# Attention with selection and softmax interleaved, modulation rows summed by matmuls, and the first gather behind the boundary

## The chip, the cores and the metric

One core of one Trainium2 chip runs the whole layer in one launch. The metric is the device time of that core in microseconds, lower is better.

## What is computed

One decoder layer on 512 tokens of width 1024. The reference, cut to what this change touches:

```python
mod = silu(c) @ w_ada + b_ada                 # six rows of 1024
sh1, sc1, gt1, sh2, sc2, gt2 = split(mod, 6)
u = x * (1 + sc1) + sh1
p = u @ w_in                                   # feeds the RWKV-7 and the attention heads
# attention: rmsnorm, index scores, the 128 best causal keys per query, softmax with ALiBi over them
score = sum_h iw[q, h] * relu(iq[q, h] . ik[s])
sel = top_k(where(causal, score, -1e30), 128)
o = softmax(logits[sel] - slope * dist) @ c_lat[sel] @ w_uv
x = layernorm(alpha * x + (1 + gt1) * (concat(rwkv, attention) @ w_out))
u = x * (1 + sc2) + sh2
x = layernorm(alpha * x + (1 + gt2) * MoE(u))  # top 4 of 32 experts, clamped SwiGLU
```

## The kernel before, in words

`build` calls seven stages in turn: `project`, `attend`, `prepare`, `scan`, `route`, `experts`, `finish`. Each is a block of five instruction streams (TensorE, ScalarE, VectorE, GpSimd, SyncE), written out by hand with semaphores, and all engines meet at its end. The order of the work is the order of the code; there is no scheduler. A DMA is issued by the queue of the engine in whose stream it stands.

- `project` (L143): SyncE loads `w_ada` in 16 pieces of 512 KB through a ring of 8, with the four slabs of x among them (L219, L226), then column groups of `w_in`. VectorE multiplies each piece by its column of silu(c) and adds it up (L334). TensorE sums over partitions with 32 products of one column (L250). ScalarE rounds `w_in` to its high part (L280), makes `uT` (L289, L292), and TensorE multiplies in three passes (L264).
- `attend` (L354): `w_q_up` and `idx_w_q` products (L453), their copies by ScalarE (L540), index products per query tile i and head (L462), relu by ScalarE (L546), weighted addition on VectorE (L614). Selection takes 16 rounds: `max` finds the eight best of a row (L621), `match_replace` marks them (L626), for the tiles 1, 2 and 3 (256, 384 and 512 columns) in turn; tile 0 needs none. Then L631 and L636 make a bias of it. TensorE meanwhile sums the later `w_ada` columns, eight pieces each for gate1/shift2 and scale2/gate2, with 32 equal columns of silu(c) as `c_wide` (L480), and spreads the eight rows of 512 with products of one row (L487); ScalarE copies them to `modb` (L555). Last come 32 units (tile, head), tile by tile from 0: logits (L499), their maximum on VectorE (L646, L649), exponential (L564), four or fewer transposes (L507) and a copy (L572), product with the latent (L516), a copy on VectorE (L655), product with `w_uv` (L524), division (L656, L662). TensorE runs them three units deep: logits of u, transposes of u-1, product of u-2, output of u-3. SyncE loads the `w_ada` pieces as their ring of four comes free, `w_out`, and then writes 56 blocks of zeros to the unused rows of `y_dram` (L424), for which the stage's end waits.
- `prepare` (L666): decay, key norm and bonus of the RWKV heads, mostly VectorE (L777 is a reciprocal of 3.35 us, four times); ScalarE's exponentials (L751 to L754) for g of 2 and 3 wait for VectorE's scaling of g-2.
- `scan` (L806): delta rule in chunks, all engines; VectorE first waits for `w_out`.
- `route` (L1133): output projection, layer norm, router, ranks of tokens within experts. SyncE stores `u2`, loads the first expert's `w_dn` (L1210) and then twelve bias transfers (L1212 to L1219). GpSimd gathers the first expert's 128 rows of `u2` by index into `modb` (L1330), as soon as `ids_first` is there (L1471).
- `experts` (L1474): 35 blocks in a fixed order, TensorE bound. The first starts with transposes of the gathered rows (`turn_x_big`, L1663), their copy (L1852), and in `gate_first` four bias products of one row (L1792), then the products with weights (L1691). VectorE works out where every token goes (L1999 on); SyncE needs its result for the next expert's weights.

## Time and profile before

| what | value |
|---|---|
| runs of the kernel before | 1799.94, 1800.84, 1807.91 us; median 1800.84 |
| profiled execution | 1805.17 us, span 1803.4 us |
| busy share of the span | TensorE 89%, VectorE 33%, ScalarE 14%, GpSimd 7% |
| mean granted TensorE clock | 0.933 of full |
| stages, first instructions at | attend 152.05, prepare 333.47, scan 392.91, route 565.62, experts 667.22 us |

Times within the trace count from the span's start. A timeline row gives an instruction's start, its duration, and in brackets how long its engine had been idle and what released it. Merged rows (xN) give the stretch from the first start to the last end. In a window's row each engine has its busy time and count of instructions, then come the TensorE clock that was granted (1.00 is 2.4 GHz, 0.50 is 1.2 GHz), the share of DMA time and GB/s.

### The profile page before, as it was taken

The numbers are of one execution on the slowest core, as the hardware profiler recorded it, in microseconds if no ns is written. First come the engines' busy times: TensorE is split into PE (matmuls) and PEld (weight loads), VectorE is DVE, ScalarE is ACT, GpSimd is POOL, SyncE is SP. The second block draws the span as 40 slices with busy tenths as digits, with TensorE's granted clock in tenths as the row PEclk, the third lists the DMA queues.
The fourth block names the chain that finished last, engine by engine and source line by source line (L and its number), as shares of the span: only waits on it lengthen the run. The fifth ranks groups of instructions, "written<-read, shape, count | busy, mean of one in ns | idle before, by whom it ended". The sixth has DMA issues, their size and how long they took to land. (4 is left out here: it accounts for less than half of the span.)

```text
span 1803.4 us, 22324 instructions
## 1 busy us (share of the span) xinstructions
PE 1602.3 (89%) x9049; PEld 793.4 (44%) x9049; DVE 589.9 (33%) x1206; ACT 252.0 (14%) x477; POOL 125.1 (7%) x115
## 2 busy tenths in 40 slices
PE   2998879528888959999989999999999999999994
PEld 2784227327775534334323334444444444334331
DVE  5224866394445756202111211021021021112114
ACT  1322325413322110000000000000000000000000
POOL 1340000001110000000000000000000000000003
PEclk9998859759978969999999999999999999999998
DMA  8223189300004347998899799999999999998896
GB/s 334 69 67 129 70 342 211 83 35 3 3 3 147 132 163 241 408 413 323 352 412 413 314 397 413 424 415 402 418 377 373 420 375 370 423 406 349 360 386 263
DMA packets 98142, 506.67 MB, mean 281 GB/s; under 512 B 12487, under 2 KB 22388, under 8 KB 46388
## 3 DMA queue, kind: packets, MB, share of 16 engines
q1 hardware_dynamic: 80566, 466.65, 66.2%
q0 software_dynamic: 5808, 20.45, 3.2%
q10 hardware_dynamic: 11664, 18.12, 2.8%
q8 instruction: 73, 1.20, 0.3%
q14 instruction: 31, 0.25, 0.0%
HBM read 472.94 MB, written 32.24 MB: 280 GB/s over the span
## 5 line engine op out<-in xcount | busy, mean ns | idle before, releaser
L1691 PE MATMUL ps_big<-w_gu_raw,xT_big 128*128 128x512 f32 x704 | 310.5, 598 | 0.1
L1696 PE MATMUL ps_small<-w_gu_raw,xT_small 128*64 128x512 f32 x1088 | 242.3, 596 | 3.5 <-DMA w_gu_raw<-w_gu_dram 3.5
L1691 PEld LDWEIGHTS ps_big<-w_gu_raw,xT_big 128*128 128x128 f32 x704 | 132.4, 191 | 164.4 <-issue 162.5
L1702 PE MATMUL ps_y<-w_out_sb,hT_big 128*128 128x512 f32 x352 | 156.3, 597 | 0.0
L1696 PEld LDWEIGHTS ps_small<-w_gu_raw,xT_small 128*64 128x64 f32 x1088 | 74.6, 137 | 149.6 <-issue 138.3
L1709 PE MATMUL ps_y<-w_out_sb,hT_small 128*64 128x512 f32 x544 | 122.4, 602 | 2.3 <-DMA w_out_sb<-w_dn_dram 2.2
L1935 DVE COPY hT_small<-ps_small 128x512 f32<-128x512 f32 x17 | 11.8, 691 | 289.6 <-PE ps_small L1686 289.6
L1696 PE MATMUL ps_big<-w_gu_raw,xT_big 128*64 128x512 f32 x448 | 99.7, 596 | 0.9 <-DMA w_gu_raw<-w_gu_dram 0.9
L1702 PEld LDWEIGHTS ps_y<-w_out_sb,hT_big 128*128 128x128 f32 x352 | 65.1, 190 | 78.0 <-issue 77.7
L1956 DVE TENSOR_SCALAR cat_tm<-ps_small 128x512 f32<-128x512 f32 x17 | 11.8, 692 | 255.9 <-PE ps_small L1696 255.9
L1862 ACT ACTIVATE cat_tm<-cat_tm 128x1024 f32<-128x1024 f32 (+1 forms) x18 | 16.0, 891 | 556.6 <-DVE cat_tm L1943 556.6
L1709 PEld LDWEIGHTS ps_y<-w_out_sb,hT_small 128*64 128x64 f32 x544 | 37.7, 138 | 79.3 <-issue 73.9
L1858 ACT COPY hT_big<-ps_big 128x1024 f32<-128x1024 f32 (+1 forms) x18 | 15.2, 847 | 306.0 <-PE ps_big L1679 297.9
L1696 PEld LDWEIGHTS ps_big<-w_gu_raw,xT_big 128*64 128x64 f32 x448 | 30.7, 137 | 60.7 <-issue 56.8
L264 PE MATMUL project_bank<-uT_high,w_in_high 128*128 128x512 f32 (+1 forms) x144 | 57.1, 397 | 0.0
L264 PE MATMUL project_bank<-uT_low,w_in_high 128*128 128x512 f32 (+1 forms) x144 | 56.8, 394 | 0.0
L264 PE MATMUL project_bank<-uT_high,w_in_low 128*128 128x512 f32 (+1 forms) x144 | 56.8, 394 | 0.0
L1969 DVE TENSOR_TENSOR modb<-ps_y,modb 128x1024 f32<-128x1024 f32 x11 | 13.5, 1225 | 131.4 <-PE ps_y L1702 131.4
L1049 POOL TENSOR_TENSOR LV<-ABT,consts_sb 128x256 f32<-128x256 f32 x40 | 29.1, 727 | 370.2 <-ACT ABT L1022 324.1
L1709 PE MATMUL ps_y<-w_out_sb,hT_big 128*64 128x512 f32 x224 | 53.3, 616 | 0.7 <-DMA w_out_sb<-w_dn_dram 0.5
L314 POOL TENSOR_TENSOR w_in_low<-w_in_sb,w_in_high 128x1024 fp32r<-128x1024 f32 (+1 forms) x18 | 46.8, 2602 | 95.7 <-ACT w_in_high L280 95.7
L1626 POOL DMA_INDIRECT modb<-u_dram,ids x14 | 13.1, 939 | 488.9 <-PE ps_big L1663 488.9
(399 smaller groups left out, 1982.4 us busy)
## 6 DMA issues: line engine op xcount, KB each, us to landing
w_gu_raw<-w_gu_dram SPq DMA_DIRECT2D x256, 1024.0 KB, 12.8
w_out_sb<-w_dn_dram SPq DMA_DIRECT2D x128, 1024.0 KB, 13.4
w_out_sb<-w_ada_dram SPq DMA_DIRECT2D x16, 1024.0 KB, 8.6
y_dram<-cat_tm SPq DMA_DIRECT2D x56, 256.0 KB, 4.8
w_out_sb<-w_ada_dram SPq DMA_DIRECT2D x16, 512.0 KB, 10.5
y_dram<-modb ACTq DMA_DIRECT2D x11, 512.0 KB, 7.8
w_in_sb<-w_in_dram ACTq DMA_DIRECT2D x5, 1024.0 KB, 5.1
y_dram<-y_small ACTq DMA_DIRECT2D x34, 128.0 KB, 7.1
```

The source lines that it names most:

```text
L264: last = pe.matmul(ps_p[j % 4][0:m, :], w[:, j % 2, c, 0:m], u[:, c, :], start=(c == 0 and w is wh and u is uh), stop=(c == KC - 1 and w i ...
L314: pool.tensor_tensor(wl[:, j % 2, :, 0:m], win[:, j // GT % WBUF, :, (j % GT) * P:(j % GT) * P + m], wh[:, j % 2, :, 0:m].bitcast(F32), AL ...
L1049: pool.tensor_tensor(LV[h][:, :, :], ABT[h][:, :, :], bc(sh.const(f"lev{n}"), NT), ALU.mult).then_inc(pool_step[h], 1)
L1626: pool.indirect_dma_start(sh.modb[0:32 * t, 0:D], None, sh.u2_dram, bass.IndirectOffsetOnAxis(ap=at[0:32 * t, row // P:row // P + 1], axis ...
L1691: last = pe.matmul(ps[:, q, :], xT[:, n, :], wg[n][:, q * 512:(q + 1) * 512], start=False, stop=(n == NG - 1))
L1696: last = pe.matmul(ps[HB * (q % 2):HB * (q % 2) + HB, q // 2, :], xT[:, n, 0:HB], wg[n][:, q * 512:(q + 1) * 512], start=False, stop=(n == ...
L1702: last = pe.matmul(ps_y[:, q, :], hT[:, (2 * n + k) * P:(2 * n + k + 1) * P], wd[:, n, k, q * 512:(q + 1) * 512], start=False, stop=(n == ...
L1709: last = pe.matmul(ps_y[HB * q:HB * q + HB, 0, :], hT[:, at * HB:(at + 1) * HB], wd[:, n, k, q * 512:(q + 1) * 512], start=False, stop=(n ...
L1858: act.copy(hT_b[:, 0:2 * t * P], hT_b_ps[:, 0:2 * t * P]).then_inc(hb_ready, 1)
L1862: act.activation(sg_b[:, 0:256 * t], gt_b[:, 0:256 * t], ACT.Sigmoid, scale=SWIGLU_ALPHA).then_inc(sgb_ready, 1)
L1935: v.tensor_copy(hT_s[:, :], hT_s_ps).then_inc(hs_ready, 1)
L1969: v.tensor_tensor(y_b, ps_y[:, :, :].rearrange("p q n -> p (q n)"), gate2, ALU.mult).then_inc(yb_ready, 1)
```

## The change

Projection: each `w_ada` piece is multiplied on TensorE by `c_wide` into four strips of 32 partitions, and the result is copied, turned by four transposes and picked up by VectorE. The later modulation columns are cut in two halves: gate1/shift2 within attention (pieces 0 to 7), scale2/gate2 in preparation (pieces 8 to 15), with `load_rows` issued in three stages; `w_out` is loaded in preparation. The zero blocks are written in the scan. In attention, tile 3 is scored first, the index products come ahead of the query products, and VectorE's stream carries selection rounds of one tile between additions or logits of others; ScalarE takes the `o_lat` copy, and division is done once for eight heads. The units run in tile order 0, 3, 2, 1. In routing, bias transfers come ahead of `w_dn`, one piece of the output projection ahead of the first gate, and the first gather moves to the experts' stage, with the bias products ahead of its transposes.

The core of the diff:

```diff
--- before.py
+++ after.py
...
+        def load_rows(eng, n):
+            g, c = divmod(n, KC)
+            if n >= 4:
+                eng.wait_ge(sh.rows_used, n - 3)
+            eng.dma_start(sh.rows_ring[:, n % 4, :], io["w_ada"][0, c * P:(c + 1) * P, 2 * D * (g + 1):2 * D * (g + 2)]).then_inc(sh.rows_in[n % 4], 16)
...
             for n in range(N_G):
                 ada_piece(n)
-                if n % 4 == 3:
+                if n % 4 == 1:
...
             for g in range(1, WBUF):
                 win_group(sp, g)
+            sp.wait_ge(ada_used, N_G)
+            for n in range(4):
+                sh.load_rows(sp, n)
...
+            pe.wait_ge(c_ready, 2)
+            pe.wait_ge(bias_in, 16)
+            for q in range(4):
+                pe.matmul(ps_part[32 * q:32 * q + 32, :], sh.const("ones")[0:1, 0:32], bias_row[:, q * 512:(q + 1) * 512], start=True, stop=False)
+            for n in range(N_G):
+                pe.wait_ge(ada_in[n % RING], 16 * (n // RING + 1))
+                for k in range(2):
+                    q = 2 * (n % 2) + k
+                    last = pe.matmul(ps_part[32 * q:32 * q + 32, :], sh.c_wide[:, n // 2, :], ada[:, n % RING, k * 512:(k + 1) * 512],
+                                     start=False, stop=(n // 2 == KC - 1))
+                last.then_inc(ada_used, 1)
...
+            act.wait_ge(ada_used, N_G)
+            act.copy(mod_part, ps_part[:, :]).then_inc(part_taken, 1)
             high(0)
             high(1)
-            act.wait_ge(mod1_ready, 1)
+            act.wait_ge(mod1_ready, 2)
...
-            for k in range(N_G):
-                v.wait_ge(ada_in[k % RING], 16 * (k // RING + 1))
-                if k >= 2:
-                    v.wait_ge(ada_used, k - 1)
-                a = acc0[:, (k % 2) * HALF:(k % 2 + 1) * HALF]
-                v.scalar_tensor_tensor(a, ada[:, k % RING, :], c_act[:, k // 2:k // 2 + 1], a, ALU.mult, ALU.add).then_inc(ada_used, 1)
...
+    ORDER = (0, 3, 2, 1)
+    UNITS = [(i, h) for i in ORDER for h in range(HEADS)]
+    ROUNDS = TOPK // 8
...
+        q_steps = [("q", 0), ("q", 1)] + [("a", h) for h in range(4)] + [("q", 2), ("q", 3)] + [("a", h) for h in range(4, 8)]
...
-            for n in range(2 * KC):
-                g, c = divmod(n, KC)
-                if n >= 4:
-                    sp.wait_ge(ada_used, n - 3)
-                sp.dma_start(ada[:, n % 4, :], io["w_ada"][0, c * P:(c + 1) * P, 2 * D * (g + 1):2 * D * (g + 2)]).then_inc(ada_in[n % 4], 16)
-            sp.wait_ge(ada_used, 2 * KC)
-            sp.dma_start(sh.w_out[:, :, :], io["w_out"][0].rearrange("(c p) n -> p c n", p=P)).then_inc(sh.w_out_in, 16)
-            sp.wait_ge(zeros_ready, 1)
-            for at in UNWRITTEN:
-                sp.dma_start(sh.y_dram[at:at + C, :].rearrange("p (a n) -> p a n", a=2), zeros).then_inc(y_zeroed, 16)
-            sp.wait_ge(y_zeroed, 16 * len(UNWRITTEN))
+            for n in range(4, KC + 4):
+                sh.load_rows(sp, n)
+            sp.wait_ge(aw_in, 64)
...
+            def rows_piece(n):
+                pe.wait_ge(sh.rows_in[n % 4], 16 * (n // 4 + 1))
+                for q in range(4):
+                    last = pe.matmul(bank[5][32 * q:32 * q + 32, :], sh.c_wide[:, n, :], sh.rows_ring[:, n % 4, q * 512:(q + 1) * 512], start=False, stop=(n == KC - 1))
+                last.then_inc(sh.rows_used, 1)
...
+            for n in range(2):
+                rows_piece(n)
+            pe.wait_ge(rinv_ready, 1)
+            pe.matmul(bank[1][:, :], ones[0:1, :], root[0:1, 0, :], start=True, stop=True).then_inc(spread_done, 1)
+            pe.matmul(bank[7][:, :], ones[32:33, :], root[32:33, 0, :], start=True, stop=True).then_inc(spread_done, 1)
...
+            for n in range(HEADS, len(idx_units)):
+                index_scores(n)
+                step = n - HEADS
+                if step < len(q_steps):
+                    kind, x = q_steps[step]
+                    b = bank[step % 2]
+                    if step >= 2:
+                        pe.wait_ge(q_copied, step - 1)
+                    if kind == "q":
+                        pe.matmul(b[:, :], wq[:, 0, x * P:(x + 1) * P], q_lat[:, 0, :], start=True, stop=False)
+                        pe.matmul(b[:, :], wq[:, 1, x * P:(x + 1) * P], q_lat[:, 1, :], start=False, stop=True).then_inc(q_done, 1)
+                    else:
+                        pe.matmul(b[:, :], wuk[half(x), x // 2, :], qT[half(x), x // 2, :], start=True, stop=True).then_inc(q_done, 1)
+                if step >= 10:
+                    rows_piece(step - 8)
...
+                if u >= 2:
+                    w = u - 2
+                    act.wait_ge(pv_done, w + 1)
+                    if w >= 2:
+                        act.wait_ge(o_done, w - 1)
+                    act.copy(o_lat[:, w % 2, :], bank[4 + w % 2][:, 0:P]).then_inc(olat_ready, 1)
...
+            v.wait_ge(rooted, 2)
+            v.reciprocal(root[0:64, 0, :], root[0:64, 0, :]).then_inc(rinv_ready, 1)
+            v.wait_ge(spread_done, 1)
             for n in range(2):
-                v.wait_ge(rooted, n + 1)
...
+            def choose(i, r):
+                k = (i + 1) * P
+                if r:
+                    v.wait_ge(replaced[i], r)
+                v.max(best[:, i, :], score[:, i, 0:k]).then_inc(found_max[i], 1)
+                v.wait_ge(found_max[i], r + 1)
+                v.match_replace(score[:, i, 0:k], best[:, i, :], score[:, i, 0:k], TAKEN).then_inc(replaced[i], 1)
...
+            def divide(t):
+                sums = slice(t * HEADS, (t + 1) * HEADS)
+                v.wait_ge(o_done, (t + 1) * HEADS)
+                v.reciprocal(stat[:, 3, sums], stat[:, 2, sums]).then_inc(rsum_ready, 1)
+                v.wait_ge(rsum_ready, t + 1)
+                v.tensor_tensor(sh.cat[:, ORDER[t], D_GROUP:2 * D_GROUP].rearrange("p (h c) -> p h c", c=C),
+                                bank[6 + t % 2][:, :].rearrange("p (h c) -> p h c", c=C),
...
+            for n in range(HEADS):
+                add_index(n)
+            make_bias(0)
+            v.wait_ge(score_added, HEADS)
+            for r in range(ROUNDS):
+                choose(3, r)
+                add_index(HEADS + r)
+            make_bias(3)
...
-            for r in range(TOPK // 8):
-                for i in range(1, NT):
-                    k = (i + 1) * P
-                    if r:
-                        v.wait_ge(top_step, steps - NT + 2)
-                    v.max(best[:, i, :], score[:, i, 0:k]).then_inc(top_step, 1)
-                    steps += 1
-                for i in range(1, NT):
-                    k = (i + 1) * P
-                    v.wait_ge(top_step, steps - NT + 2)
-                    v.match_replace(score[:, i, 0:k], best[:, i, :], score[:, i, 0:k], TAKEN).then_inc(top_step, 1)
-                    steps += 1
-            v.wait_ge(top_step, steps)
-            for i in range(1, NT):
...
+            for r in range(ROUNDS):
+                choose(2, r)
+                if r >= 2:
+                    logits(r - 2)
+            make_bias(2)
+            for r in range(ROUNDS):
+                choose(1, r)
+                if r < 15 and r % 3 != 2:
+                    logits(14 + r - r // 3)
+            make_bias(1)
+            for u in range(3 * HEADS, 4 * HEADS):
+                logits(u)
+            divide(3)
 
...
+            for n in range(KC + 4, 2 * KC):
+                sh.load_rows(sp, n)
+            sp.wait_ge(sh.rows_used, 2 * KC)
+            sp.dma_start(sh.w_out[:, :, :], io["w_out"][0].rearrange("(c p) n -> p c n", p=P)).then_inc(sh.w_out_in, 16)
...
+            for c in range(KC):
+                n = KC + c
+                pe.wait_ge(sh.rows_in[n % 4], 16 * (n // 4 + 1))
+                for q in range(4):
+                    last = pe.matmul(bank[0][32 * q:32 * q + 32, :], sh.c_wide[:, c, :], sh.rows_ring[:, n % 4, q * 512:(q + 1) * 512], start=False, stop=(c == KC - 1))
+                last.then_inc(sh.rows_used, 1)
...
+                if g == 1:
+                    act.wait_ge(sh.rows_used, 2 * KC)
+                    act.copy(rows_part[:, :], bank[0][:, :]).then_inc(rows_taken, 1)
+            for q in range(4):
+                act.wait_ge(rows_spread, q + 1)
+                act.copy(sh.modb[:, (4 + q) * 512:(5 + q) * 512], bank[2 + q % 2][:, :]).then_inc(rows_copied, 1)
...
+            for at in UNWRITTEN:
+                sp.dma_start(sh.y_dram[at:at + C, :], zeros[:, :]).then_inc(y_zeroed, 16)
...
-            for n in range(KC // 2):
-                sp.dma_start(wd[:, n, :, :], io["w_dn"][0, 0].rearrange("(c p a) n -> p c a n", p=P, a=2)[:, n, :, :]).then_inc(sh.w_dn_in[n], 16)
...
+            for n in range(KC // 2):
+                sp.dma_start(wd[:, n, :, :], io["w_dn"][0, 0].rearrange("(c p a) n -> p c a n", p=P, a=2)[:, n, :, :]).then_inc(sh.w_dn_in[n], 16)
...
             attended(0, 0)
+            attended(0, 1)
             pe.wait_ge(gn_in, 64)
             gate(0)
-            attended(0, 1)
             attended(1, 0)
+            attended(1, 1)
             gate(1)
-            attended(1, 1)
+            attended(2, 0)
             turn_scan(0)
...
-        @block.gpsimd
-        def _(pool):
-            for k in range(2):
-                pool.wait_ge(u2_stored[k], 16 * NT // 2)
-            pool.wait_ge(ids_first_ready, 1)
-            pool.indirect_dma_start(sh.modb[:, 0:D], None, sh.u2_dram, bass.IndirectOffsetOnAxis(ap=sh.ids_first[:, 0:1], axis=0)).then_inc(sh.xb_in, 16)
...
+            pool.indirect_dma_start(x_b, None, sh.u2_dram, bass.IndirectOffsetOnAxis(ap=sh.ids_first[:, 0:1], axis=0)).then_inc(xb_in, 16)
...
-                    if q == 2:
-                        pe.wait_ge(xb_ready, 1)
                     pe.matmul(ps_b[:, q, :], sh.const("ones")[0:1, :], sh.bias_raw[0:1, q * 512:(q + 1) * 512], start=True, stop=False)
+                pe.wait_ge(xb_in, 16)
+                for c in range(KC):
+                    last = pe.transpose(xT_first_ps[:, c, :], x_b[:, c * P:(c + 1) * P], ident)
+                last.then_inc(xb_turned, 1)
+                pe.wait_ge(xb_ready, 1)
...
-            turn_x_big(0, BIG[0][1])
...
-            x_big(0, BIG[0][1])
+            act.wait_ge(xb_turned, 1)
+            act.copy(xT_b[:, :, :], xT_first_ps).then_inc(xb_ready, 1)
```

Where the order of the instructions moves, first VectorE in attention. L614 and L649 are the additions, MAX and MATCH_REPLACE the selection, L684 and L687 the logits' maximum and its negation. Before, the end of the additions and the first rounds:

```order
L614 SCALAR_TENSOR_TENSOR score<-relu,iw_tm,score 128x256 x8
L614 SCALAR_TENSOR_TENSOR score<-relu,iw_tm,score 128x384 x8
L614 SCALAR_TENSOR_TENSOR score<-relu,iw_tm,score 128x512 x8
L621 MAX best<-score 128x8 x3
L626 MATCH_REPLACE score<-best,score 128x256
L626 MATCH_REPLACE score<-best,score 128x384
L626 MATCH_REPLACE score<-best,score 128x512
```

Now, around the end of tile 3's rounds:

```order
L655 MAX best<-score 128x8
L657 MATCH_REPLACE score<-best,score 128x512
L649 SCALAR_TENSOR_TENSOR score<-relu,iw_tm,score 128x256
L663 TENSOR_SCALAR score<-score 128x512
L665 SCALAR_TENSOR_TENSOR score<-consts_sb,score 128x512
L655 MAX best<-score 128x8
L657 MATCH_REPLACE score<-best,score 128x384
L655 MAX best<-score 128x8
L657 MATCH_REPLACE score<-best,score 128x384
L655 MAX best<-score 128x8
L657 MATCH_REPLACE score<-best,score 128x384
L684 ISA relu,softmax_stats<-attend_bank,score 128x128
```

The three tiles' maxima no longer stand side by side: each replacement follows its own maximum, and the first logits follow the third round of tile 2.

TensorE in attention, from the first index product of 384 columns (L454 index, L504 and L505 query, L507 the product with `w_uk`, L446 a `w_ada` piece). Now:

```order
L454 MATMUL attend_bank<-ik,cat_tm 128x384
L504 MATMUL attend_bank<-q_lat,w_q_up_sb 128x512
L505 MATMUL attend_bank<-q_lat,w_q_up_sb 128x512
L454 MATMUL attend_bank<-ik,cat_tm 128x384
L504 MATMUL attend_bank<-q_lat,w_q_up_sb 128x512
L505 MATMUL attend_bank<-q_lat,w_q_up_sb 128x512
L454 MATMUL attend_bank<-ik,cat_tm 128x384
L507 MATMUL attend_bank<-qT,w_uk_sb 128x512
```

Before, the same products in one piece each:

```order
L453 MATMUL attend_bank<-q_lat,w_q_up_sb 128x512 x8
L453 MATMUL attend_bank<-q_lat,idx_w_q_sb 128x512 x8
L462 MATMUL attend_bank<-ik,q_abs 128x256 x8
L462 MATMUL attend_bank<-ik,q_abs 128x384 x8
L462 MATMUL attend_bank<-ik,q_abs 128x512 x8
L468 MATMUL attend_bank<-qT,w_uk_sb 128x512 x8
L475 MATMUL attend_bank<-modb,consts_sb 32x512 x8
L480 MATMUL attend_bank<-w_out_sb,c_wide 32x512 x64
L487 MATMUL attend_bank<-q_lat,consts_sb 128x512 x8
```

The query products and six of the `w_ada` pieces have moved between the later index products, eight pieces have left the stage.

GpSimd at the boundary from routing to the experts (the branch is the boundary). Before:

```order
L1325 UNCONDITIONAL_BRANCH
L1330 DMA modb<-u_dram,ids_first 128x1024
L1135 UNCONDITIONAL_BRANCH
L1620 UNCONDITIONAL_BRANCH
L1636 MEMSET fence 1x5
```

Now:

```order
L1697 UNCONDITIONAL_BRANCH
L1713 DMA modb<-u_dram,ids_first 128x1024
L1714 MEMSET fence 1x5
L1716 TENSOR_TENSOR fence<-fence 1x1
```

The gather stands behind the boundary, and routing holds no instruction of GpSimd.

## Rows read from the trace of the kernel before

**Rows 1.** Timeline, projection: start us, us, engine line op out<-in xcount [idle before <-releaser]
```profile
28.63 5.02 DVE L334 SCALAR_TENSOR_TENSOR pT<-w_out_sb,c_act,pT 128x1024 f32<-128x1024 f32 x4 [1.19 <-DMA w_out_sb<-w_ada_dram]
...
36.36 1.99 ACT L280 CAST w_in_high<-w_in_sb 128x1024 fp32r<-128x1024 f32 x2 [29.09 <-DMA w_in_sb<-w_in_dram]
...
42.55 0.78 ACT L289 ACTIVATE cat_tm<-project_bank,mod 128x512 f32<-128x512 f32 x1 [4.20 <-DVE mod L340]
```

**Rows 2.** Timeline, the front of attention
```profile
157.91 6.56 DVE L583 RECIPROCAL roots<-roots 128x512 f32<-128x512 f32 x2 [3.33 <-ACT roots L532]
...
167.61 8.88 PE L453 MATMUL attend_bank<-q_lat,w_q_up_sb 128*128 128x512 f32 x16
...
185.28 17.22 DVE L614 SCALAR_TENSOR_TENSOR score<-relu,iw_tm,score 128x256 f32<-128x256 f32 x24 [10.07 <-ACT relu L546]
```

**Rows 3.** Timeline, VectorE, softmax units and next stage
```profile
264.41 0.29 DVE L646 CUSTOM_DVE_ANT_0 relu<-attend_bank,score 128x128 f32<-128x128 f32 x1 [11.76 <-PE attend_bank L499]
...
322.45 0.28 DVE L662 TENSOR_SCALAR cat_tm<-attend_bank,softmax_stats 128x64 f32<-128x64 f32 x1 [0.28 <-PE attend_bank L524]
...
333.52 1.67 DVE L760 TENSOR_SCALAR pT<-pT,cols 128x512 f32<-128x512 f32 x4 [10.79 <-PEq L358]
```

**Rows 4.** Timeline, SyncE's queue
```profile
252.33 77.00 SPq L424 DMA_DIRECT2D y_dram<-cat_tm  x56
```

**Rows 5.** Groups by form, VectorE, 185 to 333 us
```profile
L626 DVE MATCH_REPLACE8 score<-best,score 128x512 f32<-128x512 f32 x16 | 10.8, 674 | 0.0
...
L621 DVE MAX8 best<-score 128x8 f32<-128x384 f32 x16 | 8.7, 541 | 0.0
...
L621 DVE MAX8 best<-score 128x8 f32<-128x256 f32 x16 | 6.7, 417 | 0.0
```

**Rows 6.** Timeline, VectorE's logits, first of each size and the last
```profile
273.93 0.42 DVE L646 CUSTOM_DVE_ANT_0 relu<-attend_bank,score 128x256 f32<-128x256 f32 x1
...
285.73 0.56 DVE L646 CUSTOM_DVE_ANT_0 relu<-attend_bank,score 128x384 f32<-128x384 f32 x1 [0.33 <-PE attend_bank L499]
...
300.71 0.69 DVE L646 CUSTOM_DVE_ANT_0 relu<-attend_bank,score 128x512 f32<-128x512 f32 x1 [0.54 <-PE attend_bank L499]
...
317.06 0.69 DVE L646 CUSTOM_DVE_ANT_0 relu<-attend_bank,score 128x512 f32<-128x512 f32 x1 [0.54 <-PE attend_bank L499]
...
317.79 0.15 DVE L649 TENSOR_SCALAR softmax_stats<-softmax_stats 128x1 f32<-128x1 f32 x1
```

**Rows 7.** Windows of 8 us with all engines; one w_ada piece from the timeline
```profile
256.00:264.00 8.00, 6.72 (x13) 2.51 (x11) 0.00 (x0) 3.82 (x7) 0.00 (x0) 0.50 1.01 384
...
304.00:312.00 8.00, 8.00 (x51) 5.92 (x51) 4.63 (x21) 4.83 (x12) 0.00 (x0) 1.00 0.96 208
...
440.00:448.00 8.00, 5.32 (x103) 5.05 (x99) 4.59 (x11) 0.98 (x3) 1.45 (x2) 0.57 0.01 2
...
249.91 1.94 PE L480 MATMUL attend_bank<-w_out_sb,c_wide 128*32 128x512 f32 x8 [0.48 <-DMA w_out_sb<-w_ada_dram]
```

**Rows 8.** Timeline, preparation and the scan's first step behind w_out
```profile
361.84 1.86 PE L725 MATMUL prepare_bank<-consts_sb,rk_prod 128*128 128x2 f32 x8 [2.25 <-DVE rk_prod L772]
...
385.17 0.63 ACT L751 ACTIVATE decays<-cum 128x512 f32<-128x512 f32 x1 [23.33 <-DVE pT L793]
...
398.95 0.42 DVE L1070 TENSOR_TENSOR ARB<-scan_bank,consts_sb 128x256 f32<-128x256 f32 x1 [0.41 <-ACT ABT L1022]
```

**Rows 9.** Timeline, the boundary from routing to the experts
```profile
659.37 0.16 DVE L1471 CAST ids_first<-route_mix 128x1 int32<-128x1 f32 x1 [1.09 <-PE route_mix L1322]
...
660.41 1.12 POOL L1330 DMA_INDIRECT modb<-u_dram,ids_first  x1 [118.26 <-DVEq L1135]
...
667.22 0.09 POOL L1636 MEMSET fence<- 1x5 f32 x1 [5.69 <-POOLq L1135]
...
669.12 7.19 PE L1792 MATMUL ps_big<-cat_tm,consts_sb 1*128 1x512 f32 x8
...
676.24 5.50 PE L1691 MATMUL ps_big<-w_gu_raw,xT_big 128*128 128x512 f32 x8
```

More of the change, by code:

```diff
@@ L246, in _ @@
                 last.then_inc(x_turned, 1)
-                if c == 1:
-                    pe.wait_ge(acc_done, 1)
-                    for k in range(2 * KC):
-                        last = pe.matmul(ps_mod[:, k:k + 1], acc0[:, k * P:(k + 1) * P], sh.const("ones")[:, 0:1], start=True, stop=True)
+                if c == 0:
+                    pe.wait_ge(part_taken, 1)
+                    for k in range(4):
+                        last = pe.transpose(ps_mod[:, k * P:(k + 1) * P], mod_part[:, k * P:(k + 1) * P], ident)
                     last.then_inc(mod1_summed, 1)
-            pe.wait_ge(mod1_ready, 1)
+            pe.wait_ge(mod1_ready, 2)
             for j in range(COL_TILES):
@@ L354, in attend @@
 def attend(nc, io, sh):
-    UNITS = [(i, h) for i in range(NT) for h in range(HEADS)]
+    ORDER = (0, 3, 2, 1)
+    UNITS = [(i, h) for i in ORDER for h in range(HEADS)]
+    ROUNDS = TOPK // 8
     SCALE = C ** -0.5
@@ new lines, in _ @@
+            pe.matmul(bank[7][:, :], ones[32:33, :], root[32:33, 0, :], start=True, stop=True).then_inc(spread_done, 1)
+            pe.wait_ge(aw_in, 64)
+            pe.wait_ge(lat_ready, 2)
+            for n in range(NPAIR):
+                if n == 1:
+                    pe.wait_ge(lat_ready, 3)
+                if n >= 2:
+                    pe.wait_ge(iq_copied, n - 1)
+                for k in range(2):
+                    last = pe.matmul(bank[6 + n % 2][:, :], wi[:, k, n * P:(n + 1) * P], q_lat[:, k, :], start=(k == 0), stop=(k == 1))
+                last.then_inc(iq_done, 1)
@@ L482, in _ @@
[L482 to L491 removed]
+            pe.wait_ge(iq_copied, NPAIR)
@@ new lines, in logits @@
+            def logits(u):
+                i, h = UNITS[u]
+                k = (i + 1) * P
+                v.wait_ge(l_done, u + 1)
+                if u >= 2:
+                    v.wait_ge(prob_ready, u - 1)
+                if h == 0:
+                    v.wait_ge(bias_ready, u // HEADS + 1)
+                v.tensor_tensor_reduce(logit[:, u % 2, 0:k], bank[u % 2][:, 0:k], score[:, i, 0:k], SLOPES[h], TAKEN,
+                                       ALU.add, ALU.max, stat[:, 0, u:u + 1]).then_inc(l_ready, 1)
+                v.wait_ge(l_ready, u + 1)
+                v.tensor_scalar(stat[:, 1, u:u + 1], stat[:, 0, u:u + 1], -1.0, None, ALU.mult).then_inc(nmax_ready, 1)
+                if u >= HEADS + 4 and u % HEADS == 4:
+                    divide(u // HEADS - 1)
```

242 lines of the change are left out of this document (105 added, 137 removed).

## The prediction

> **What bounds the kernel now.** The program runs seven stages one behind the other; every engine waits at each boundary, so I read the trace stage by stage. The page's busy shares (TensorE 89%) are an average in which the expert stage, some 1,100 us long, hides the front. That stage is TensorE at work without a break, and no product of it changes: what comes before it decides.
>
> The timeline of the projection stage comes first. VectorE sums the sixteen pieces of `w_ada` until 33.65 us, thirty-two small products turn that into columns, and ScalarE makes its first `uT` tile at 42.55, though its two casts of `w_in` were done at 38.35 [rows 1].
>
> In attention the reader is to see VectorE in three long stretches: additions from 185.28, the selection until 250, and after an idle wait of 11.76 us the 32 softmax units from 264.41 to 322.7 [rows 2, 3]. TensorE and ScalarE have little to do while VectorE selects, and VectorE waits for them in the units. The next stage starts at 333.52, 10.8 us behind the last unit [rows 3]: SyncE is still issuing 56 stores of zeros, 77.0 us long [rows 4]. Last comes the boundary to the experts. Routing's last instruction ends at 659.5 and nothing runs until 667.22, the end of the first gather; then the bias products of one row take 7.2 us, and the first product with weights is at 676.24 [rows 9].
>
> **The change part by part.**
>
> *Projection: 4.1 us less.* The sixteen updates on VectorE (20 us) and 32 column products (6.8) go; TensorE adds each piece as it lands. The fourth slab of x now comes ahead of the last piece. Five slabs took 5.02 + 1.19 = 6.2 us [rows 1], so that piece lands 1.25 later, near 33.7. Its products cost at most 1.94, the time of a piece at the lower clock [rows 7]; a copy of 0.6, four transposes and two small VectorE operations make the columns by 38.0. ScalarE's casts end at 38.35, so the first tile is at 38.4, not 42.55. The price of such a piece with two column groups is bounded by 0.9 and 3.9 (one or two rows' worth); I take 1.94. Four early rows of `w_ada` (4 MB) load behind `w_in`, under 100 us of products.
>
> *Attention, its front: 6.2 us less.* One reciprocal over 64 partitions stands for two of 6.56 us together, 3.3 less [rows 2]. Ahead of the root's spread TensorE now has bias rows and two `w_ada` pieces, 1.94 each [rows 7], and the spread itself: about 6.7 us, of which some 0.9 hides under the reciprocal. The query products (16 passes, 8.88 us [rows 2]) no longer stand before the index products. So 3.3 + 8.9 less, 5.8 more, and 0.2 for copies: the first addition starts at 179.1 instead of 185.28. Bounds: 3 and 9 us.
>
> *Attention, the middle.* The 24 additions cost 17.2 as now [rows 2]. A selection round on one tile is a maximum and a replacement, equally long, plus 0.08, less 0.07 that overlaps: 1.36 at 512 columns, 1.09 at 384, 0.83 at 256 [rows 5]. Sixteen rounds of each: 21.8 + 17.4 + 13.3 = 52.5, against 47.5 for the three tiles together now; the 5.0 more is the wait between a pair that nothing covers. Between them stand logits of 24 units. One of 512 takes 0.69 and its negation begins 0.73 behind the start, so 0.80 in all [rows 6]; 384 gives 0.67, 128 gives 0.40. That is 8 x 0.80 + 8 x 0.67 + 8 x 0.40 = 15.0. Output copies go to ScalarE, and division is done once for eight heads, 0.8 each time: 1.6. Four biases: 3.1.
>
> Stalls I count apart. Eight spreads kept VectorE idle 11.76 us [rows 3]; four remain, 5.9, of which 4.6 lie under the bias and three selection rounds: 1.3. Units of 512 columns are paced by TensorE, busy 8.00 of 8.00 us, at (317.06 - 300.71)/7 = 2.34 each [rows 6, 7]; six lie in rounds of 1.89, so 2.7 too much, and TensorE's lead covers 0.7: 2.0. Before them TensorE has one-row products and units of 128 with long gaps, so I expect it at 1.2 GHz when the big units begin: 3.0. Together 6.3.
>
> *Attention, its end.* Eight units of 256 columns remain without selection at (285.73 - 273.93)/8 = 1.48 [rows 6], seven of them 10.4, and 4.0 for the last one's way through the engines: 14.4. Sum from 179.1: 17.2 + 52.5 + 15.0 + 1.6 + 3.1 + 6.3 + 14.4 = 110.1, end 289.2. The 56 stores are no longer in this stage, so the next starts at 289.5 instead of 333.5: **44.0 us less**. Bounds 32 and 52.
>
> *Preparation: 0.5 us more.* Eight pieces (1.94 each) follow the bonus products; four have to load. The bonus products end 30.2 us into the stage [rows 8], the last piece by about 47.9, ScalarE's copy right behind. Its next exponential comes at 51.7 as it is, after 23.33 us of idling [rows 8]: 3 us of cover. Four copies at the stage's end queue behind the last exponentials, 0.5 beyond VectorE. `w_out`, 4 MB behind the last piece, needs some 12 us, to about 60; the scan's VectorE waits for it ahead of its row at 65.4 [rows 8]. If either cover fails, VectorE waits with it; bounds 0 and 8 more.
>
> *Scan: nothing.* The 56 stores (77.0 us [rows 4]) run under 173 us in which no large transfer runs. SyncE queues nothing behind them but its own end. GpSimd's added clearing is done before its first scan step. Bounds 0 and +3.
>
> *Routing: nothing.* `attended(0, 1)` before `gate(0)` gives VectorE the gate 2 to 3 us later, but TensorE's work is the same and it never pauses there. Bounds -1 and +2.
>
> *Boundary: 5.7 us less.* With no gather issued in routing, I read the 7.7 us as that gather's landing, so the stage ends near 659.9. Bias transfers are ahead of the 4 MB of `w_dn` and have landed. The bias products run 660.2 to 667.4 while the gather (issued at 661, behind the same traffic, in by 667) flies; transposes 1.9, copy 1.0; first weights at 670.5 instead of 676.24 [rows 9]. SyncE's expert loads and the placement chain on VectorE start as much earlier. Bounds 0 and 8.
>
> **Sum:** 4.1 + 44.0 - 0.5 + 5.7 = 53.3 us. The profiled execution took 1805.2, which gives 1751.9; it stood 4.3 above the median of 1800.8 (the three runs span 8 us), so against the median it is 1747.5, and I forecast **1748 us**.
>
> **The rivals.**
>
> *The clock stays low (slower).* TensorE's granted clock is 1.00 (2.4 GHz) with dense work from 304 us, but 0.50 (1.2 GHz) through one-row products that fill 6.72 of 8 us, and 0.57 in a scan window with 5.32 busy [rows 7]. The interleaving spreads small products over VectorE's rounds. If TensorE ran at 1.2 GHz from the first selection round to the end, units 8 to 31 would cost 45.5 more (their own time again), less the 5 counted, and its 29 us of work in the first sixteen rounds would double, with 22 us not covered: 63 us more, 1811, 0.6% slower. It turns from gain to loss when over 85% of that stretch runs low. Against it: a TensorE that is late has no gaps. The Trainium skill, TensorE: Matmul & The Clock Gate, section HAM oscillation, says that waits between short groups of matmuls send the engine back to half rate each time, with every group beginning cold; by that rule the time would be this rival's 1811. The trace agrees only for the scan. 4%.
>
> *Half of that:* low clock and exposed waits only in the rounds with units, 15 us more: 1763. For it, the spacing in the scan; 15%.
>
> *The boundary waits for SyncE's transfers, not for the gather.* All traffic there also ended within a microsecond of 667, so the trace cannot tell. Then the gather is only issued at 666, and the 5.7 are gone: 1754. 12%.
>
> *The covers in preparation fail,* `w_ada` rows coming late: 8 us, 1756. 5%.
>
> **How the numbers follow.** The forecast has 64%. Attention's bounds alone put it between 1740 and 1760. The range must take in the half-clock case with some spread, so **1735 to 1772**; about 6% lie below, 12% above. A measurement of this kernel can tell about 0.5% (9 us) from no change: faster needs a time below 1792. Forecast and the last three rivals all are, save tails of 4%; the clock rival gives slower. Faster 0.93, same 0.03, slower 0.04.
>
> **What would show it.** First `uT` tile at 38.4. First addition near 27 us into attention; selection pairs of 1.36, 1.09 and 0.83; attention 137 to 138 us long instead of 181.5, with no idle end. Clock 1.00 from the tenth round of the second tile on; near 0.50 there is the rival. Preparation 59.9 us. At the experts' boundary no idle of 7.7 us, and the bias products before the gather lands. I am wrong if attention takes over 150 us, or if the boundary still idles.

## The result and the profile after

The changed kernel takes **1748.1 us** (median of four runs, 1745.4 to 1752.5) against 1801.6 for the kernel before in the same rounds: ratio 0.9699, 95% interval 0.9666 to 0.9732. Forecast were 1748, within 1735 to 1772. A second set gave 1750.6 against 1804.0, ratio 0.9696 (0.9667 to 0.9724). The profiled execution took 1752.5 (span 1750.7).

The total hides errors that cancel. By stage, from the first instructions of each:

| stretch | before, us | after, us | difference | forecast |
|---|---|---|---|---|
| start to attention | 152.1 | 147.7 | -4.4 | -4.1 |
| attention | 181.4 | 131.6 | -49.8 | -44.0 |
| preparation | 59.4 | 63.1 | +3.7 | +0.5 |
| scan | 172.8 | 179.8 | +7.0 | 0 |
| routing | 93.9 | 94.1 | +0.2 | 0 |
| routing's end to first weights | 16.7 | 10.7 | -6.0 | -5.7 |
| first weights to the end | 1127.2 | 1123.8 | -3.4 | 0 |

The timeline of the projection, changed kernel (columns as in the rows before):

```profile
33.56 1.05 PE L260 MATMUL project_bank<-w_out_sb,c_wide 128*32 128x512 f32 x4 [0.20 <-DMA w_out_sb<-w_ada_dram]
36.24 1.99 ACT L304 CAST w_in_high<-w_in_sb 128x1024 fp32r<-128x1024 f32 x2 [0.99 <-DMA w_in_sb<-w_in_dram]
38.13 0.77 ACT L315 ACTIVATE cat_tm<-project_bank,mod 128x512 f32<-128x512 f32 x1
```

The last piece is multiplied at 33.56, and the first `uT` tile has no idle time ahead of it: it follows ScalarE's casts at 38.13, as forecast (38.4; 42.55 before [rows 1]). In attention:

```profile
152.22 3.34 DVE L621 RECIPROCAL roots<-roots 64x512 f32<-64x512 f32 x1 [0.34 <-ACT roots L561]
...
155.62 3.53 PE L446 MATMUL attend_bank<-w_out_sb,c_wide 128*32 128x512 f32 x16
...
173.16 6.75 DVE L649 SCALAR_TENSOR_TENSOR score<-relu,iw_tm,score 128x512 f32<-128x512 f32 x8 [1.40 <-ACT relu L572]
...
232.95 0.69 DVE L684 CUSTOM_DVE_ANT_0 relu<-attend_bank,score 128x512 f32<-128x512 f32 x1 [0.61 <-PE attend_bank L526]
...
263.68 0.42 DVE L684 CUSTOM_DVE_ANT_0 relu<-attend_bank,score 128x256 f32<-128x256 f32 x1 [0.17 <-DVE score L665]
...
266.99 0.42 DVE L684 CUSTOM_DVE_ANT_0 relu<-attend_bank,score 128x256 f32<-128x256 f32 x1 [2.10 <-PE attend_bank L526]
...
278.07 0.20 DVE L670 RECIPROCAL softmax_stats<-softmax_stats 128x8 f32<-128x8 f32 x1 [3.15 <-PE attend_bank L551]
...
279.32 1.68 DVE L836 TENSOR_SCALAR pT<-pT,cols 128x512 f32<-128x512 f32 x4 [0.33 <-PEq L377]
```

The first addition comes 25.5 us into the stage (33.2 before). From there to the last bias at 263.5 VectorE stands still for only 1.6 us in four waits, of which 0.61 is the longest; only behind the selection does it wait for TensorE again. The next stage starts 0.33 us behind the last division, not 10.8 [rows 3]. The windows of the same stretch (columns as in [rows 7]) show TensorE's clock:

```profile
206.00:214.00 8.00, 4.31 (x12) 1.81 (x12) 7.72 (x20) 4.39 (x7) 0.00 (x0) 0.76 0.96 400
214.00:222.00 8.00, 5.82 (x24) 5.21 (x25) 7.65 (x32) 3.57 (x17) 0.00 (x0) 0.50 0.01 3
222.00:230.00 8.00, 7.33 (x37) 5.07 (x36) 7.66 (x31) 4.23 (x18) 0.00 (x0) 0.89 0.00 0
230.00:238.00 8.00, 8.00 (x53) 6.17 (x53) 6.75 (x21) 5.14 (x16) 0.00 (x0) 1.00 0.01 2
```

It is at 1.2 GHz from 210.1 to 223.8, while TensorE has spreads and units of 128 columns with gaps, and at 2.4 GHz again when the first product of 512 columns starts at 225.17. From 230 on TensorE is busy all the time and VectorE most of it. The boundary to the experts, timeline:

```profile
616.09 0.16 DVE L1547 CAST ids_first<-route_mix 128x1 int32<-128x1 f32 x1 [1.09 <-PE route_mix L1405]
...
616.55 7.16 PE L1868 MATMUL ps_big<-cat_tm,consts_sb 1*128 1x512 f32 x8 [0.50 <-PEq L1218]
...
617.24 1.77 POOL L1713 DMA_INDIRECT modb<-u_dram,ids_first  x1 [118.57 <-POOLq L1218]
...
623.80 1.97 PE L1871 MATMUL ps_small<-consts_sb,modb 128*128 128x128 f32 x8
626.93 5.18 PE L1769 MATMUL ps_big<-w_gu_raw,xT_big 128*128 128x512 f32 x8 [1.16 <-ACT xT_big L1965]
```

The bias products run while the gather flies, and the transposes follow them with no wait: the products end at 623.71 and the gather lands at 623.76, so neither holds up the other. Then the scan, which I had as unchanged. Its windows by head pair (from one `ABT` copy to the next), of before and then of the changed kernel:

```profile
398.45:436.71 38.26, 31.85 (x856) 29.52 (x853) 18.60 (x45) 11.88 (x30) 7.27 (x10) 0.94 0.08 31
436.71:477.16 40.45, 33.30 (x875) 30.69 (x870) 19.31 (x48) 11.87 (x29) 7.27 (x10) 0.92 0.01 3
```

```profile
347.92:389.72 41.80, 33.09 (x856) 30.27 (x853) 19.48 (x46) 11.86 (x29) 7.64 (x10) 0.89 0.94 215
389.72:437.14 47.42, 38.71 (x874) 35.74 (x868) 19.41 (x48) 11.86 (x30) 7.26 (x10) 0.80 0.68 147
```

and, from its timeline, SyncE's stores and one of five gaps of TensorE in these two pairs for which the profile names no releaser:

```profile
349.33 71.25 SPq L962 DMA_DIRECT2D y_dram<-zero_rows  x56
...
413.34 0.91 PE L1013 MATMUL scan_bank<-T,LV 64*64 64x64 f32 x23 [2.10 <-issue]
```

With the DMA at 0.94 busy TensorE stood still 4.7 us in all "for nothing that the profile shows" (0.49, 0.60, 0.57, 0.93 and 2.10), and its clock was lower, 0.89 and 0.80 instead of 0.94 and 0.92. The kernel before had no such gap in its scan.

The places of the gaps tell what TensorE waits for. Here are two more of them, and the line of the DMA view from 342 to 425 us for the queue that carries its instructions (packets, MB, share of the DMA time):

```profile
363.21 0.50 PE L1024 MATMUL scan_bank<-TT,Z 64*64 64x64 f32 x9 [0.49 <-issue]
...
368.08 0.50 PE L1024 MATMUL scan_bank<-TT,Z 64*64 64x64 f32 x9 [0.60 <-issue]
```

```profile
q8 instruction: 12, 0.20, 0.9%
```

From one gap's end to the next TensorE starts 256, 256, 256 and 1280 instructions (products and weight loads), always a multiple of 256. Over all profiles of this case the scans have 35 such gaps, and each ends 1.3 to 1.6 us behind the end of a 16 KB packet of q8. So TensorE stands still because its next instructions have not arrived. They also come later: the second to sixth packet of the scan start 41 to 107 instructions ahead of the place where TensorE would run out in the changed kernel, and 201 to 249 ahead in the kernel before. That they queue behind the stores is the likely reason, but no run here shows it directly.

### The profile page after: what moved, and what is told of

It reads as the page before. It is cut to its first block and busy times, and to the rows that moved or that the text cites. A ratio compares the mean times of both kernels' runs of the same rounds, so it can differ in the third digit from the quotient of the medians.

```text
span 1750.7 us, 22267 instructions
## 1 busy us (share of the span) xinstructions
PE 1611.2 (92%) x9097; PEld 788.2 (45%) x9097; DVE 554.5 (32%) x1099; ACT 257.5 (15%) x510; POOL 127.2 (7%) x116
## 5 line engine op out<-in xcount | busy, mean ns | idle before, releaser
L1769 PEld LDWEIGHTS ps_big<-w_gu_raw,xT_big 128*128 128x128 f32 x704 | 132.4, 191 | 163.9 <-issue 160.7
L2024 DVE TENSOR_SCALAR cat_tm<-ps_big 128x1024 f32<-128x1024 f32 (+1 forms) x18 | 18.3, 1017 | 84.1 <-PE ps_big L1769 63.7
```

Of the source, the lines that this page charges most:

```text
L1769: last = pe.matmul(ps[:, q, :], xT[:, n, :], wg[n][:, q * 512:(q + 1) * 512], start=False, stop=(n == NG - 1))
L2024: v.tensor_scalar(gt.rearrange("p (q n) -> p q n", q=t), halves[:, :, :, 0], LIMIT, None, ALU.min).then_inc(gtb_ready, 1)
```

## The experiments

Lengths of stages are from the one profiled execution of each kernel, times are medians.

**Zero stores, twice as many** (a spare tensor takes the second 56):

```diff
             for at in UNWRITTEN:
                 sp.dma_start(sh.y_dram[at:at + C, :], zeros[:, :]).then_inc(y_zeroed, 16)
+            for at in UNWRITTEN:
+                sp.dma_start(sh.spare_dram[at:at + C, :], zeros[:, :]).then_inc(y_zeroed, 16)
...
```

> The changed kernel with 56 more stores of the same zeros, to a spare tensor in device memory, right behind the 56 of the scan. Theory A (the stores lengthen the scan, because TensorE stalls with no releaser while they are in flight: 179.8 us instead of 172.7): the scan takes 185 to 189 us and the whole 6 to 9 us more than the changed kernel. Rival B (the 7 us are a chance of the granted clock in one execution): the scan stays between 172 and 180 us and the whole within 2 us of the changed kernel.

The scan took 178.4 us, the whole 1754.4 (ratio 0.9743, 0.9711 to 0.9774). Gaps without a releaser were 5.4 us (4.7 in the changed kernel), one of them in the third pair, where stores now run as well; yet that pair took 40.6 us against 41.7 without them. The cost in the scan doesn't double with the stores: there theory A fell, and B's range was met. The whole leans the other way: its median is 6.3 us above the changed kernel's 1748.1, where A had 6 to 9 and B at most 2; but the intervals of the two kernels overlap, and the profiled execution was the fastest of its four (1745.9). So this run decides between neither, and the next ones have to.

**Zero stores, one in flight:**

```diff
-            for at in UNWRITTEN:
+            for n, at in enumerate(UNWRITTEN):
+                if n:
+                    sp.wait_ge(y_zeroed, 16 * n)
...
```

> The changed kernel with each zero store issued only when the one before it has landed, so that one is in flight instead of about four. Theory A: the stalls without a releaser go, the scan takes 173 to 176 us, the last store lands before the scan ends, the whole is 4 to 7 us below the changed kernel. Rival B (chance of the clock) and rival C (any store in flight stalls TensorE, whatever their number): no gain, scan of 178 to 184 us.

The gaps went (0.2 us in all), but a store took 3.0 us from issue to issue: SyncE was at it for 168.8 us, and the last pair lasted 48.7 us. The other engines were done at 510.8, the last store landed at 516.8 and the next stage started at 518.6, 7.8 us behind the engines, where the changed kernel has 1.6. Scan 181.2, whole 1747.1 (0.9653 to 0.9747): no gain is shown, but not for the rivals' reasons; the forecast that the last store lands in time was wrong.

**Zero stores, two in flight**, with a semaphore for even and one for odd ones:

```diff
+            for n, at in enumerate(UNWRITTEN):
+                if n >= 2:
+                    sp.wait_ge(y_zeroed[n % 2], 16 * (n // 2))
...
```

> The changed kernel with two zero stores in flight instead of about four (each waits for the one two places ahead). Singly they took 3.0 us each and the last landed at the scan's very end, which then waited for them. Theory (many stores in flight stall TensorE without a releaser; one by one they didn't, but came too late): stores of 1.5 to 1.8 us, all landed before the last quarter of the scan, stalls without a releaser under 1 us in all, scan of 174 to 178 us, whole 1 to 5 us below the changed kernel. Rival (the granted clock alone sets the scan's length): stalls go as well, but the scan stays at 178 to 181 us.

> The changed kernel with two zero stores in flight, timed in more rounds. Theory (many stores in flight cost the scan some 5 us): scan of 174 to 176 us again, whole 2 to 6 us below the changed kernel of the same rounds. Rival (174.2 us was a chance of the clock): scan of 178 us or more, whole within 1 us.

Windows by head pair, first two of the first of these runs, and its stores:

```profile
346.47:388.88 42.41, 36.53 (x854) 33.48 (x852) 19.29 (x46) 11.86 (x30) 7.40 (x10) 0.78 0.69 164
388.88:431.24 42.36, 35.26 (x877) 32.44 (x872) 19.32 (x48) 11.85 (x29) 7.26 (x10) 0.85 0.74 164
```

```profile
347.65 93.31 SPq L964 DMA_DIRECT2D y_dram<-zero_rows  x56
```

A store takes 1.7 us, the gaps are 0.31 us in all (none in the second run), and the scan took 174.2 and 174.4 us in the two runs, as the theory says; the rival had 178 or more. TensorE's packets of instructions came 71 to 211 instructions ahead in the second run, where the changed kernel had 41 to 107. The whole was 1746.9, and in the longer comparison 1746.6 (0.9653 to 0.9717) beside 1750.6 of the changed kernel (0.9667 to 0.9724): the 4 us are within the noise of whole runs, so the gain is seen in the stage alone.

**Zero stores back in attention**, behind the `w_ada` transfers, the zeros written by GpSimd:

```diff
             for n in range(4, KC + 4):
                 sh.load_rows(sp, n)
+            sp.wait_ge(zeros_ready, 1)
+            for at in UNWRITTEN:
+                sp.dma_start(sh.y_dram[at:at + C, :].rearrange("p (a n) -> p a n", a=2), zeros).then_inc(y_zeroed, 16)
+            sp.wait_ge(y_zeroed, 16 * len(UNWRITTEN))
...
```

> The changed kernel with the 56 zero stores in attention again, behind its w_ada transfers, with the stage's end waiting for them; the scan has none. Theory (the stores cost the scan about 7 us): attention 8 to 14 us longer (its end waits for SyncE), scan 172 to 175 us, whole +2 to +8 us. Rival (the stores cost the scan nothing, its 180 us are the clock's): scan 178 us or more, whole +9 to +15 us.

Its timeline:

```profile
206.33 73.62 SPq L440 DMA_DIRECT2D y_dram<-cat_tm  x56
```

```profile
284.16 1.68 DVE L847 TENSOR_SCALAR pT<-pT,cols 128x512 f32<-128x512 f32 x4 [4.91 <-PEq L377]
```

SyncE issued them from 206, earlier than I had reckoned, so attention's end waits 4.9 us, not 8 to 14: stage 136.1 us, 4.5 more. The scan took 175.0, 4.8 less and not the rival's 178. Whole 1752.5 (0.9692 to 0.9760), which overlaps the changed kernel's interval.

**The kernel before with its stores moved to the scan**, nothing else (in `attend` of before lines L422 to L425 out, in `scan` the lines of the change in).

> The kernel before with its 56 zero stores moved from attention to the scan, nothing else. Theory: attention ends with VectorE's last division, 10 to 11 us earlier; the scan takes 4 to 8 us more than 172.8; whole 2 to 7 us below the kernel before. Rival (the stores are free in the scan): whole 10 to 11 us below.

The median is 1806.0 us over ten executions; one of them took 3431.6 us and is not in the ratio, the other nine lie between 1788.9 and 1808.2. The ratio is 0.9997 (0.9969 to 1.0025), which is anything from 5.6 us less to 4.5 us more: no gain is shown, the rival's 10 to 11 us are excluded, and the theory's 2 to 7 are not all. Attention was 11.0 us shorter as forecast, but the scan took 181.0 (+8.2), preparation 61.5 (+2.1), and routing with the boundary 3.7 more in this execution. Moving the stores alone is no gain that can be told, since the scan gives back most of what attention saves.

**The gather back in routing:**

```diff
+        @block.gpsimd
+        def _(pool):
+            for k in range(2):
+                pool.wait_ge(u2_stored[k], 16 * NT // 2)
+            pool.wait_ge(ids_first_ready, 1)
+            pool.indirect_dma_start(sh.modb[:, 0:D], None, sh.u2_dram, bass.IndirectOffsetOnAxis(ap=sh.ids_first[:, 0:1], axis=0)).then_inc(sh.xb_in, 16)
...
```

> The changed kernel with the first expert's gather issued in the routing stage again, nothing else changed. Theory (the stage's end waits for the gather's landing): all engines idle 6 to 8 us at the boundary, the first product with weights comes 4 to 6 us later behind the routing's last VectorE instruction than in the changed kernel (10.8 us there), whole +4 to +6 us. Rival (the boundary waited for SyncE's transfers, which now are issued in another order): no idle, no difference in the whole.

Timeline at its boundary:

```profile
616.86 1.12 POOL L1413 DMA_INDIRECT modb<-u_dram,ids_first  x1 [118.32 <-DVEq L1218]
...
623.22 7.16 PE L1874 MATMUL ps_big<-cat_tm,consts_sb 1*128 1x512 f32 x8 [7.44 <-PEq L1218]
```

The idle time is back, 7.2 us, with the bias transfers ahead of `w_dn` all the same. First weights 17.4 us behind routing's end instead of 10.7; whole 1758.3 (0.9723 to 0.9787), 10 above the changed kernel's 1748.1, of which the boundary is 6.8. Both are more than the theory's 4 to 6; why the whole lost another 3 us stays open. The gather landed at 622.85 and the next stage's first product starts at 623.22. The rival, that the boundary waits for SyncE's transfers, is out.

**The bias transfers behind `w_dn` again**, the gather as changed (the loop over `n` of `w_dn` moved ahead of the loop over `at`).

> The changed kernel with the twelve bias transfers behind the four of w_dn again, the gather still behind the boundary. Theory (the order is what lets the bias products start at the boundary): they wait 2 to 5 us for their bias, first weights 1 to 4 us later, whole +1 to +4 us. Rival (the bias would have landed anyway, or the gather's landing decides): first weights within 0.5 us of the changed kernel.

```profile
622.93 7.19 PE L1868 MATMUL ps_big<-cat_tm,consts_sb 1*128 1x512 f32 x8 [6.37 <-DMA modb<-b_dn_dram]
630.05 1.97 PE L1871 MATMUL ps_small<-consts_sb,modb 128*128 128x128 f32 x8
```

The bias products wait 6.4 us for a bias transfer, longer than the 2 to 5 I expected; first weights at 16.4 us, 5.7 later than in the changed kernel and as late as before (16.7). Whole 1755.6 (0.9687 to 0.9784), an interval that overlaps the changed kernel's. So at the boundary neither half of this edit is worth anything without the other.

**All units behind the selection:**

```diff
             for r in range(ROUNDS):
                 choose(2, r)
-                if r >= 2:
-                    logits(r - 2)
             make_bias(2)
             for r in range(ROUNDS):
                 choose(1, r)
-                if r < 15 and r % 3 != 2:
-                    logits(14 + r - r // 3)
             make_bias(1)
-            for u in range(3 * HEADS, 4 * HEADS):
+            for u in range(4 * HEADS):
```

> The changed kernel with VectorE's logits taken out of the selection rounds of tiles 2 and 1: all 32 units run behind the last bias. Theory (the interleaving hides the units' work of TensorE and ScalarE under the selection): the rounds take 38 us alone and the units 57 us behind them, instead of 68 together: attention 24 to 32 us longer, whole +24 to +32 us. Rival (most of attention's gain comes from the front, the additions between rounds and the stores, and VectorE would wait for TensorE either way): under 12 us.

Attention took 160.4 us, 28.8 more, the whole 1779.7 (0.9838 to 0.9895). Over half of attention's gain is this interleaving. With the 7.7 us by which the first addition comes earlier and the 11.0 that attention lost when the stores left it (in the kernel before, above), 47.5 of the 49.8 us have a source, if the three add up. Its windows show that the clock comes back here too soon after the units begin:

```profile
240.00:248.00 8.00, 0.00 (x0) 0.00 (x0) 7.45 (x25) 0.00 (x0) 0.00 (x0) 0.50 0.00 0
248.00:256.00 8.00, 5.56 (x25) 5.19 (x26) 3.66 (x22) 3.59 (x17) 0.00 (x0) 0.50 0.00 1
256.00:264.00 8.00, 7.41 (x45) 5.29 (x45) 3.52 (x17) 5.01 (x20) 0.00 (x0) 1.00 0.00 0
```

**The changed kernel once more**, to see what varies.

> The changed kernel as it is, profiled a second time beside the next two. Theory (attention is set by VectorE and TensorE's work, preparation and scan by the granted clock and the stores): attention within 0.3 us of 131.6, preparation between 58 and 63, scan between 177 and 182 us, whole 1744 to 1753 us. Rival (the first profile's stages were a chance): attention off by over 1 us.

Attention 131.5, preparation 60.9, scan 186.0, the first three pairs at clocks of 0.85, 0.76 and 0.76 and 2.5 us of gaps in the first. Attention repeats: over the eight profiles in which its code is the same it took 131.5 or 131.6 us seven times and 132.4 once. The scan was longer than the theory's range.

**Small units in pairs**, on top of two stores in flight:

```diff
                 choose(2, r)
-                if r >= 2:
-                    logits(r - 2)
+                if 2 <= r < 6:
+                    logits(2 * r - 4)
+                    logits(2 * r - 3)
+                elif r >= 6 and r % 4 != 1:
+                    logits(r + 2 - (r > 9) - (r > 13))
...
                 choose(1, r)
-                if r < 15 and r % 3 != 2:
-                    logits(14 + r - r // 3)
+                if r % 2 == 0:
+                    logits(16 + r // 2)
```

> The kernel with two zero stores in flight, and VectorE's stream in attention changed: the eight units of 128 columns two per round in rounds 2 to 5 of tile 2, the eight of 512 in its rounds 6 to 15, the eight of 384 in every other round of tile 1. Theory (TensorE is busy without a pause from 230 to 262 us, and starts the big units 5 us too late): attention 1 to 3 us shorter, at 128.6 to 130.6. Rival (VectorE then waits for ScalarE and TensorE between two small units, and what is gained is given back): 131.3 us or more.

```profile
217.38 0.29 DVE L684 CUSTOM_DVE_ANT_0 relu<-attend_bank,score 128x128 f32<-128x128 f32 x1 [0.66 <-PE attend_bank L526]
...
220.43 0.29 DVE L684 CUSTOM_DVE_ANT_0 relu<-attend_bank,score 128x128 f32<-128x128 f32 x1 [0.81 <-PE attend_bank L526]
...
264.95 0.42 DVE L684 CUSTOM_DVE_ANT_0 relu<-attend_bank,score 128x256 f32<-128x256 f32 x1 [0.17 <-DVE score L665]
```

The rival held: VectorE waits 2.2 us in four places around the small units, its last bias is done 1.3 us later (264.95 against 263.68 for the first unit behind it), and attention took 132.9 us. TensorE had slack afterwards (6.17 of 8 us busy from 254 to 262, where the changed kernel had 7.43), so in this stretch VectorE is the bound, not TensorE. The whole was 1744.6 (0.9648 to 0.9702), the lowest median of all, but not clear of its neighbours.

## Why the prediction was right, and where it wasn't

**Projection:** 4.4 us against 4.1, right by its mechanism, as far as the timeline shows it; no run takes this edit back. The term that was too high is the cost of a piece, 1.05 us instead of 1.94, near the lower bound of 0.9: TensorE's clock was 1.00 there.

**Attention, front:** first addition 25.5 us in, not 27.1, read from the timeline and not tested by a run. The term that was too high is the work ahead of the root's spread: the reciprocal begins 4.6 us into the stage, not 5.9, and two `w_ada` pieces took 3.5 us, not 3.9.

**Attention, middle:** the sums of additions, selection, logits, divisions and biases were 89.4; from 173.16 to 263.51 are 90.4 us, less 1.6 of waits 88.8. The stalls, forecast at 6.3, were those 1.6. The step that failed is the clock at the first big units (3.0), since TensorE was back at 2.4 GHz at 223.8, before the first product of 512 columns at 225.17; the pace of units in rounds (2.0) and the wait for the spreads (1.3) were too high as well.

**Attention, end:** 15.5 instead of 14.4. SyncE no longer holds up the stage.

**The clock rival** needed over 85% of the stretch from the first selection round to the end at 1.2 GHz; from 174 to 278 the windows have 1.00 in all but those from 206 to 230. Its half (15 us) didn't happen in attention either. The rule of the Trainium skill, TensorE: Matmul & The Clock Gate, section HAM oscillation, would have had each short group begin cold after its wait. The trace agrees in 214 to 222 (5.82 of 8 us busy, 0.50). From 230 on the clock is 1.00: the groups wait there too, but others fill their waits (8.00 of 8 us busy in each window from 230 to 254, 6.75 or more in those up to 278), so the engine itself hardly stands still, and standing still is what the rule is about.

**Preparation:** forecast 59.9, measured 63.1, and here the step that failed is that the bounds (0 and 8 more) were for a cover that fails; none was for the clock. From the second on TensorE's key-norm rounds came 4.13 us apart at 0.50, where another execution of the same code had 2.82 at 1.00, and VectorE, which waits for their end, went on 27.3 us into the stage instead of 22.2. These 5.1 us are the whole difference between the two stages (63.1 and 58.0):

```profile
295.00:299.00 4.00, 2.80 (x7) 1.31 (x6) 0.73 (x2) 1.71 (x3) 0.00 (x0) 0.50 0.00 0
```

```profile
295.00:299.00 4.00, 1.71 (x8) 0.80 (x6) 1.06 (x2) 2.78 (x6) 0.00 (x0) 1.00 0.00 0
```

(The first row is the changed kernel, the second the one with 112 stores, whose preparation is the same.) Over the eleven profiles with the changed preparation it was 58.0 to 63.1 us, and 59.4 and 61.5 in the two with the old one: the edit itself costs nothing that can be told, and the forecast 0.5 isn't refuted by one 63.1. Both covers held: ScalarE's copy of the last piece began 2 us ahead of its exponential, and `w_out` landed 65.6 us into the stage, 4 us before VectorE needed it. The end was 0.6 us beyond VectorE (forecast 0.5).

**Scan:** "nothing, bounds 0 and +3" was the real miss. With the stores issued back to back, six executions took 177.7 to 186.0 us, mean 181.1 (and 178.4 with twice as many); with two in flight or none, five took 172.8 to 175.0, mean 173.9: some 7 us. Of these, 6.3 lie where the stores run: from the scan's start to the third pair's first `ABT` copy the six take 92.6 to 95.9 us and the five 84.2 to 90.3, while behind it the ranges overlap. I had asked only whether another transfer needs the DMA, not what 71 us of it at 0.94 do to TensorE. Shown is that gaps in which TensorE waits for its instructions come with some four in flight (2.3 to 5.4 us in a scan) and vanish at two (0.3 at most); at a mean of 3.3 us in the six they are only part of the 7. The clock over the first two pairs was also lower, 0.82 on average against 0.85, but its ranges overlap (0.76 to 0.89, 0.78 to 0.94). Whether the gaps bring it down, or it varies by chance, stays open, as does why the third pair was not slower under the doubled stores.

**Boundary:** right, 6.0 against 5.7, and its rival is refuted; but the idle time and the order of transfers were not separate causes. The prediction named the order as a condition; the run with the bias transfers behind shows that nearly all of the gain hangs on it (16.4 us to the first weights, against 16.7 before and 10.7 with both).

**From first weights on:** 3.4 us less, forecast 0. 2.2 of it are in the last 53 us, from ScalarE's last copy of `hT_big` on, which vary between 50.5 and 53.6 over the profiles. Together with attention's 5.8 it makes up for most of the 10.2 us that preparation and scan took beyond forecast: the total was right by compensation, which is luck.

## What to carry to other kernels

Where one engine works through a chain of small dependent steps, put the other stage's steps between them: with VectorE's logits taken out of the rounds of its selection, 28.8 us of attention's 49.8 were lost again. Work moved to a stage in which "nothing else uses the DMA" still has a price there: issue such stores two at a time (some 7 us less of the scan, though no whole run is clear of the noise), and check that they end before the stage. And when a boundary idles, look for the second wait right behind the first one; here each half of the edit alone left the first product with weights where it was, or 0.7 us later.

## What the runs showed of the hardware

TensorE stopped for up to 2.1 us with no semaphore to wait for while stores filled the DMA (share 0.91 to 0.96), always at the same place in a group of 256 of its instructions, and each stop ended 1.3 to 1.6 us behind a 16 KB packet of its instruction queue; at 0.69 to 0.76 no gap was over 0.31 us. A zero store of 256 KB took 1.27 us with some four in flight, 1.67 with two and 3.0 with one. And the same code got clocks of 0.76 to 0.92 over the third head pair of the scan, with no store in flight, in different executions, 45.7 to 40.5 us of time, which is why single stages of one profile carry an uncertainty of some us here.
